# The norms between the matrix products of a two-block network: another order of chunks, sums, halves, loads and stores

## What was changed

- `CHUNKS`: (3, 0) comes ahead of (2, 1); pieces 4 to 7 behind a norm are done by halves too, as a second group, and the turns are placed anew.
- VectorE's part of a norm is written out per kind (`into_layer`, `between_layers`, `at_the_end`): sums of half 1 and products with the gain stand where the code stood waiting for a root; the wait for the root is in `chunk`. ScalarE takes chunk 1 ahead of the root of half 1.
- The later chunks come one at a time after more pieces (yields 1, 2, 4, 5).
- The loads of x ahead of the first norm go by four column parts; the norms' gains and biases are loaded by a side of their own, `norm_weights`, in the next product.
- The squares of a block's sums in the last product of a layer are taken two blocks later; the result is stored by SyncE, not ScalarE, in the order of `RESULT`.
- At the start 14 more products of zeros follow the first transposes, and the first weight piece is converted after the first two chunks of x. The state-space branch's turned lower halves begin three pieces later.

```diff
+LOWER_FIRST = 5
-WARM = 8
+WARM, WARM_ON = 8, 14
-CHUNKS = ((0, 0), (1, 0), (0, 1), (1, 1), (2, 0), (2, 1), (3, 0), (3, 1))
+CHUNKS = ((0, 0), (1, 0), (0, 1), (1, 1), (2, 0), (3, 0), (2, 1), (3, 1))
+RESULT = (0, 1, 4, 5, 2, 3, 6, 7)
...
     def edge_into(n, b):
-        for q in range(HALVED):
-            b.halved[q] = ("begin", n)
-        for m, at in enumerate(((0, 0), (3, 0), (0, 1), (2, 1), (3, 1), (4, None), (5, None))):
+        for q in range(2 * HALVED):
+            b.halved[q] = ("begin", n, q // HALVED)
+        for m, at in enumerate(((0, 0), (2, 0), (0, 1), (1, 1), (3, 1), (5, 0), (7, 0))):
             b.turns[at] = (n, m + 1)
...
         b = block(weight_at(i["w_out"][0], j * BLK, BLK), KT, KT, BLK, "sum", ("mix",), j, True)
+        if j == 0:
+            beside(b, "norm_weights", 0, at=2)
...
                 beside(b, "sum_begins", 1, at=12)
+                beside(b, "norm_weights", 1, at=16)
...
# TensorE
         def at_start():
...
             pe.wait_ge(*start.dve["zeros"])
-            for _ in range(WARM):
-                pe.matmul(bank[7][:, 0:P], drained[:, 1, 0, 0:P], drained[:, 1, 0, 0:P], start=True, stop=True)
+            zeros(WARM)
             turn_input(0)
+            zeros(WARM_ON)
             yield
...
         def turned_lower():
...
-                    yield 2 + 3 * n + t
+                    yield LOWER_FIRST + 3 * n + t
...
# ScalarE
             for k in range(8):
-                if k % 2 == 0:
+                if k >= 2 and k % 2 == 0:
                     convert(k // 2)
                 act.wait_ge(*start.pe["turned", k])
                 high(4 + k % 4, 4 * (k // 2), k % 2).then_inc(*start.act("hi", k))
+                if k == 1:
+                    convert(0)
...
         def sum_begins(n):
...
-                for t in range(NT):
-                    act.dma_start(total[:, t, :], rows(i["x"][0])[:, t, :]).then_inc(*load[1]("total"))
+                for c in range(NB):
                     yield
-                    yield
-                rows_of = ("ln1_g", "ln1_b")
+                    cols = slice(c * BLK, (c + 1) * BLK)
+                    act.dma_start(total[:, :, cols], rows(i["x"][0])[:, :, cols]).then_inc(*total_in("total"))
+                yield
+                yield
+                act.wait_ge(*total_in["total"])
...
+        def norm_weights(n):
+            if n == 0:
+                act.wait_ge(*merge.pe["o_turned", 7])
+                act.wait_ge(*drain_dve[start_of["ssd_branch", NB - 1].number])
+            else:
+                act.wait_ge(*edge.dve["y", 0, 7])
+            for to, name in ((ln_g, ("ln1_g", "ln2_g")[n]), (ln_b, ("ln1_b", "ln2_b")[n])):
+                act.dma_start(to, row_of(i[name][0], D)).then_inc(*load[1]("ln", n))
+                yield
+                yield
...
             if n >= 2:
-                squares(0)
+                squares(0, NB - 2)
+                squares(0, NB - 1)
             one_over_root(0)
             if n < 3:
                 take(0)
             if n >= 2:
-                squares(1)
+                squares(1, NB - 2)
+            if n < 3:
+                take(1)
+            if n >= 2:
+                squares(1, NB - 1)
             one_over_root(1)
             if n == 3:
-                for m, (c, t) in enumerate(CHUNKS):
-                    act.wait_ge(*edge.dve["y", n, m])
-                    cols = slice(c * BLK, (c + 1) * BLK)
-                    act.dma_start(rows(out[0])[:, t, cols], total[:, t, cols]).then_inc(*out_done(n - 1, m))
                 return
-            take(1)
             take(2)
             take(3)
             yield 1
             take(4)
+            yield 2
             take(5)
-            yield 2
+            yield 4
             take(6)
...
+                    if b.kind == "sum" and b.info[0][0] == "rest" and b.info[1] >= 2 and q == 0:
+                        squares_of(blocks[b.number - 2])
...
# VectorE
+            def into_layer():
+
+                taken(ends[0], 0)
+                statistics(0)
+                mean(0)
+                chunk(0)
+                chunk(1)
+                taken(ends[0], 1)
+                low(0)
+                statistics(1)
+                mean(1)
+                low(1)
+
+            def between_layers():
+
+                third, fourth = ends
+                gain(NB - 3, 0)
+                taken(third, 0)
+                taken(fourth, 0)
+                gain(NB - 3, 1)
+                mean(0)
+                gain(NB - 2, 0)
+                chunk(0)
+                chunk(1)
+                taken(third, 1)
+                low(0)
+                taken(fourth, 1)
+                low(1)
+                gain(NB - 1, 0)
+                mean(1)
+                gain(NB - 2, 1)
+
+            def at_the_end():
+
+                third, fourth = ends
+                gain(NB - 3, 0)
+                gain(NB - 3, 1)
+                taken(third, 0)
+                taken(fourth, 0)
+                gain(NB - 2, 0)
+                mean(0)
+                gain(NB - 1, 0)
+                taken(third, 1)
+                chunk(0)
+                gain(NB - 2, 1)
+                chunk(1)
+                chunk(4)
+                taken(fourth, 1)
+                chunk(5)
+                mean(1)
+                gain(NB - 1, 1)
+                for m in (2, 3, 6, 7):
+                    chunk(m)
...
# SyncE, after the last weights
+        for m in RESULT:
+            c, t = CHUNKS[m]
+            cols = slice(c * BLK, (c + 1) * BLK)
+            sp.wait_ge(*edge.dve["y", 1 + LAYERS, m])
+            sp.dma_start(rows(out[0])[:, t, cols], total[:, t, cols]).then_inc(*result_out(m))
+        sp.wait_ge(*result_out.now)
```

More of the change, by code:

```diff
@@ L440, in emit @@
     gate_in = tally("gate_in", 16)
+    total_in = tally("total_in", 16)
     columns_in = tally("columns_in", 16)
@@ L449, in emit @@
     out_done = tally("out_done", 16)
+    result_out = tally("result_out", 16)
     start = stage("start")
@@ L627, in at_start, with zeros @@
         def at_start():
+            def zeros(n):
+                for _ in range(n):
+                    pe.matmul(bank[7][:, 0:P], drained[:, 1, 0, 0:P], drained[:, 1, 0, 0:P], start=True, stop=True)
             pe.wait_ge(*start.dve["zeros"])
-            for _ in range(WARM):
-                pe.matmul(bank[7][:, 0:P], drained[:, 1, 0, 0:P], drained[:, 1, 0, 0:P], start=True, stop=True)
+            zeros(WARM)
             turn_input(0)
+            zeros(WARM_ON)
             yield
@@ L904, in tensor @@
         stages = {"start": at_start, "shared": ssd_shared, "ssd": ssd_group, "lower": turned_lower,
-                  "gla_begin": nothing, "gla": gla_head, "heads_o": turn_heads_o, "sum_begins": nothing,
+                  "gla_begin": nothing, "gla": gla_head, "heads_o": turn_heads_o, "sum_begins": nothing, "norm_weights": nothing,
                   "edge": nothing, "skew": nothing, "latents": latents, "grouped": grouped,
@@ L930, in factor_ready @@
                 pe.wait_ge(*start.dve["lo", q + 1])
-            begins = b.halved.get(0, ("", 0))
+            begins = b.halved.get(0, ("", 0, 0))
             if begins[0] == "begin" and q % 2 == 0:
@@ L1298, in sum_begins @@
                 act.wait_ge(*edge.dve["lo", 0, 7])
[L1299 to L1308, removed]
             for t in range(NT):
@@ L1311, in sum_begins, with squares @@
                 A(total[:, t, :], total[:, t, :], ACT.Copy, scale=ALPHA).then_inc(*total_up.act("scaled", n, t))
-        def edge_stage(n):
[L1315 to L1321, removed]
+        def norm_weights(n):
[8 more added lines that the diff above has]
+                yield
+        def edge_stage(n):
+            def squares(t, j):
+                act.wait_ge(*edge.dve["sum", n, j, t])
+                act.wait_ge(*post.act.now)
+                A(junk[:, t * BLK:(t + 1) * BLK], total[:, t, j * BLK:(j + 1) * BLK], ACT.Square,
+                  accum_out=sq2[:, t, j:j + 1]).then_inc(*post.act("square", n - 2, j, t))
             def take(m):
@@ L1369, in edge_stage @@
             take(4)
+            yield 2
             take(5)
-            yield 2
+            yield 4
             take(6)
+            if n:
+                send(0, 5)
+            yield 5
             take(7)
             if n:
-                yield 3
-                send(0, 6)
                 send(1, 7)
-                yield 4
                 for t in range(NT):
+                    yield 6 + t
                     if t:
@@ L1382, in edge_stage @@
                     A(junk, total[:, t, :], ACT.Square, accum_out=hs[:, t, :]).then_inc(*edge.act("square", n, t))
-                yield 5
+                yield 8
                 root_of(edge, (n, "hs"), flat(hs))
@@ L1528, in scalar @@
         stages = {"start": at_start, "shared": ssd_shared, "ssd": ssd_group, "lower": turned_lower,
```

(61 more changed lines are left out.)

## What the kernel has to compute

```python
x = layer_norm(ALPHA * x + mix, ln1_g[l], ln1_b[l])                        # edge 0
x = layer_norm(ALPHA * x + squared_relu_mlp(x, w_up[l], w_down[l]), ln2_g[l], ln2_b[l])   # edge 1
...
h = _rms_norm(x, g_pre)                    # start of a layer of the second block
proj = jnp.einsum('bsd,de->bse', h, w_in)
...
y = jnp.einsum('bse,ed->bsd', jnp.concatenate([o_a, o_b, o_c], axis=-1), w_out)
return x + _rms_norm(y, g_post)            # edge 2 (between the layers), edge 3 (the end)
```

## Where the time went without the edit

| | |
|---|---|
| time, median of 3 runs | 2962.7 us (2957.05 to 2965.86) |
| time of the profiled execution | 2953.14 us |
| its span | 2951.7 us |
| PE busy | 2896.1 us (98%) |
| DVE busy | 1773.6 us (60%) |
| ACT busy | 1486.1 us (50%) |
| DMA, mean | 214 GB/s |
| chain that ended last: PE, DVE, DMA, ACT | 92%, 3%, 2%, 2% |

### One profiled run, no edit

How to read it: one execution, slowest core, us unless ns; L and a number is a source line. 1 busy time by engine, 2 the same in 40 slices (tenths; PEclk the granted TensorE clock), 3 DMA queues, 4 the chain that set the end, 5 groups by cost and what they waited for, 6 DMA issues and landing times.

```text
span 2951.7 us, 34802 instructions
## 1 busy us (share of the span) xinstructions
PE 2896.1 (98%) x13580; PEld 2403.7 (81%) x13580; DVE 1773.6 (60%) x2275; ACT 1486.1 (50%) x2061; POOL 81.8 (3%) x126
## 2 busy tenths in 40 slices
PE   9999999999999999999999999999899999899998
PEld 7888888888888788787888888888788888688887
DVE  5566666666655565566655555555666646566546
ACT  5456666666545564443443434434455445545544
POOL 0000000000000000000000000000000010000010
PEclk9999999999999999999999999999999999999999
DMA  7756766666766667864665655656476676576675
GB/s 235 255 180 236 235 229 224 231 227 227 254 228 234 213 230 240 291 223 135 229 201 177 200 172 197 202 164 213 142 256 209 206 222 227 170 227 216 218 219 168
DMA packets 329443, 632.07 MB, mean 214 GB/s; under 512 B 27741, under 2 KB 47005, under 8 KB 327998
## 3 DMA queue, kind: packets, MB, share of 16 engines
q1 hardware_dynamic: 269824, 508.23, 53.3%
q10 hardware_dynamic: 46702, 77.46, 8.0%
q0 software_dynamic: 12752, 44.15, 4.3%
HBM read 580.06 MB, written 49.69 MB: 213 GB/s over the span
## 4 chain that ended last, share of the span: by engine, by line
PE 92%; DVE 3%; DMA 2%; ACT 2%; issue 1%; ACTq 0%; DVEq 0%; SPq 0%
PE bank L981 28%; PE bank L983 28%; PE bank L982 28%; PE bank L614 2%; DVE w_lo L1637 1%; PE bank L835 1%; DMA raw<-in_w_gla_branch 1%; PE bank L851 1%; PE bank L708 1%; DMA raw<-in_w_in 1%; ACT w_hi L1013 1%; PE bank L843 0%; PE bank L824 0%; ACT arena L1334 0%; PE bank L682 0%
## 5 line engine op out<-in xcount | busy, mean ns | idle before, releaser
L1637 DVE TENSOR_TENSOR w_lo<-raw,w_hi 128x1024 fp32r<-128x1024 f32 (+1 forms) x980 | 1158.9, 1206 | 701.7 <-ACT w_hi L1013 689.8
L981 PE MATMUL bank<-w_lo,x_hi 128*128 128x512 f32 (+2 forms) x3888 | 1534.4, 395 | 19.7 <-DVE x_lo L1949 9.7
L983 PE MATMUL bank<-w_hi,x_lo 128*128 128x512 f32 (+2 forms) x3888 | 1513.0, 389 | 0.0
L982 PE MATMUL bank<-w_hi,x_hi 128*128 128x512 f32 (+2 forms) x3888 | 1511.9, 389 | 0.0
L1013 ACT ACTIVATE w_hi<-raw 128x1024 fp32r<-128x1024 f32 (+1 forms) x980 | 993.9, 1044 | 699.8 <-PE bank L983 253.4
L981 PEld LDWEIGHTS bank<-w_lo,x_hi 128*128 128x128 f32 x3888 | 733.2, 189 | 173.5 <-DVE x_lo L1949 11.9
L983 PEld LDWEIGHTS bank<-w_hi,x_lo 128*128 128x128 f32 x3888 | 732.9, 188 | 151.7
L982 PEld LDWEIGHTS bank<-w_hi,x_hi 128*128 128x128 f32 x3888 | 733.6, 189 | 147.2 <-issue 2.9
L1018 ACT ACTIVATE x_hi<-bank 128x512 fp32r<-128x512 f32 (+1 forms) x104 | 57.2, 588 | 291.9 <-PE bank L614 291.9
L1642 DVE TENSOR_TENSOR x_lo<-bank,x_hi 128x512 fp32r<-128x512 f32 (+1 forms) x104 | 67.0, 676 | 165.5 <-ACT x_hi L1018 165.5
L2293 POOL DMA_DIRECT2D proj<-stage x60 | 43.0, 717 | 2586.8 <-DVE stage L2168 1652.6
(11 more groups left out here) (219 smaller groups left out, 1282.7 us busy)
## 6 DMA issues: line engine op xcount, KB each, us to landing
raw<-in_w_in SPq DMA_DIRECT2D x496, 512.0 KB, 5.0
raw<-in_w_up SPq DMA_DIRECT2D x128, 512.0 KB, 4.0
raw<-in_w_down SPq DMA_DIRECT2D x128, 512.0 KB, 4.5
raw<-in_w_out SPq DMA_DIRECT2D x96, 512.0 KB, 4.8
raw<-in_w_ssd_branch SPq DMA_DIRECT2D x64, 512.0 KB, 5.6
proj<-stage POOLq DMA_DIRECT2D x60, 512.0 KB, 5.6
arena<-proj ACTq DMA_DIRECT2D x50, 512.0 KB, 4.8
raw<-in_w_gla_branch SPq DMA_DIRECT2D x32, 512.0 KB, 5.5
```

The lines of the kernel that those rows point to most:

```text
L981: pe.matmul(o, x_hi[:, xk, tokens(t)], w_lo[:, r, k, 0:b.n], start=a, stop=False)
L982: pe.matmul(o, x_hi[:, xk, tokens(t)], w_hi[:, r, k, 0:b.n], start=False, stop=False)
L983: op = pe.matmul(o, x_lo[:, xk, tokens(t)], w_hi[:, r, k, 0:b.n], start=False, stop=z_)
L1637: TT(w_lo[:, p % SPLIT_RING, 0:b.per, 0:b.n], raw[:, p % RAW_RING, 0:b.per, 0:b.n], w_hi[:, p % SPLIT_RING, 0:b.per, 0:b.n].bitcast(F32), ...
```

## Measured

Run time went down by 1.4%.

The changed kernel takes 2918.89 us (median of 4 runs, 2916.6 to 2921.33) against 2959.88 us for the kernel before on the same chip: a ratio of 0.9863, 95% interval [0.9845, 0.988], 36 to 46 us less. The two profiled executions differ by less, 2953.14 against 2919.98 us (spans 2951.7 and 2918.7, 33.0 us), since the profiled execution of before was quicker than all four timed ones and that of the changed kernel 1.1 us above its median.

A forecast was written before the change was run, and what follows sets the result against it. TensorE was taken to set the end, so only its standing, slow start and tail could shrink. The terms made about 19 us, counted as 15 off 2962.7: 2947.5 us, range 2938 to 2958.

The forecast's parts named there:

- What bounds the kernel: Whole span: TensorE works 98% of it; only its standing, slow start and what follows its last product can shrink.
- the first wait: At the norms: last sum, statistics, root, first chunk stay a dependent chain; reordering saves 1.5, 3 and 5 us behind it.
- The clock: Read 0.90 in the first 35 us, 0.93 to 0.95 at two norms; lower-clock products counted within the start's 2 us.
- The discount from 19 to 15 us: Whole sum: waits overlap and some only move to the next semaphore, so 15 us are counted of about 19.
- The start (2 us): First 35 us: zeros fill a wait and first products no longer run at the lower clock, about 2 us back.
- the end (2.5): After the last product: stores on idle SyncE as chunks get ready, third block's sum taken earlier, 2.5 us go.
- The state-space branch's turned lower halves, begun later (2 us): State-space branch: turning the lower halves later gives about 2 us back.
- The loads of x beside the gate branch, in parts (3 us): Gate branch: loading x in parts, gain and bias vectors moved behind the burst, gives about 3 us.
- The risk named: Behind norms: late, bursty weight buffers delay conversions, some 8 us lost per norm, ending near 2973 us; slower had chance 0.05.

## Afterwards

### Why the prediction was right in direction and much too small

The forecast was 2947.5 us, 15 us less than 2962.7 (which is 2947.7); measured were 2918.89 us, 41 less. The terms of its sum make 19 us, the profiled executions differ by 33.0, and nearly all of what was missed, 13.8 us, is at the three norms: 9.5 us were forecast there and 23.3 measured.

The main cause of the gain is that TensorE no longer stands in front of a later chunk's turn (the transposition of 512 normed columns of one half of the tokens), nor runs at half the clock behind it. With only the second four pieces (of 256 weight rows) behind a norm done by halves, and the chunks and their turns placed anew, the kernel before became 14.9 us faster (0.9948, interval 0.9933 to 0.9962); with only this taken back the changed kernel became 20.8 us slower. Halving and the new places of the turns were always changed together, so their shares are not shown.

- *What bounds the kernel.* TensorE, and the gain can only come from its waits, its slow start and the end: right in the main, but products ran at half clock at the norms too. Its products take the same time to a tenth wherever it does not wait (the MLP: 555.8 us in both).
- *"At the norms the first wait is a chain of dependent steps that stays; the reordering takes only the waits behind it: 1.5, 3 and 5 us."* This is the step that failed. In the first two norms TensorE had products of the other half and did not wait for the first chunk's turn at all. Its longest waits there, 3.05 and 4.25 us, were for the turn of the seventh chunk, which stood in its order ahead of products that did not need it; by an estimate from the trace, 3.1 of the 4.25 us were stood with those products ready. Between the layers there was a first wait, 3.43 us, and it did not stay: in the changed kernel, where the sums come earlier, it is 0.98. The seventh chunk's wait there was 3.46 us. The three norms gave 5.6, 7.8 and 9.9 us, of which 15.7 us are standing and 7.6 us products that ran faster.
- *The clock.* The forecast priced the half clock at the start and put it at nothing at the norms, though it named the 0.93 to 0.95 there. Behind each of the three waits for the seventh chunk, 8 to 11 products followed by 0.43 in place of 0.23 us, some 2 us each time, at a granted clock of 0.50. With that wait filled by idle products of the identity, about as long as the wait, the kernel before became 0.19% faster (interval 0.08 to 0.29%), though the turn came no earlier.
- *The discount from 19 to 15 us, since some waits will only move to the next semaphore.* Some did: the first layer's projections behind the norm take 1.4 us more, with a new wait of 1.3 us for a drained bank. But at the norms the parts add up to more than each alone: 14.7 us for the second four pieces by halves with their turns, 4.2 for all else, 23.3 together. The first alone leaves a wait of 3.1 us ahead of the second block, for the root of half 1 (the factor of the norm that all its chunks need); in the changed kernel, whose sums come earlier, it is 0.28.
- *The start (2 us) and the end (2.5).* 2.1 and 2.6: right, and by the steps named. Products of zeros fill the wait, so the first products follow each other by 0.23 us, where they followed by 0.43 before. Eight stores issued by SyncE start before the last product ends: 1.8 us of the end's gain lie behind the last chunk, 0.8 ahead of it.
- *The state-space branch's turned lower halves, begun later (2 us).* 0.7. The wait for the loaded halves (2.1 us) went; waits for the `x_lo` of the chunk before rose from 1.4 to 2.6 us.
- *The loads of x beside the gate branch, in parts (3 us).* 5.8: the mechanism was right, the size not. 3.9 us are standing that went, 1.9 products that ran faster. With the loads put back alone that stretch took 267.6 us against 262.7, so they are worth 4.9 of it.
- *The risk named,* that weight buffers come back later and in bursts when pieces 4 to 7 are halved: the profile does not show it. In the changed kernel TensorE's waits for a converted weight are 0.3 us in the whole span, as before.
- *What stays open.* The medians differ by 41 us and the traces by 33. One execution of the changed kernel with the halves taken back was 11 us longer than its three others and showed 8.9 us of waits for drained banks in the layers' projections; that executions of the kernel before differ in the same way is possible, and not shown.

### What to carry to other kernels

Before pricing a wait, find in the timeline of the engine that stands *which* instance it is and whether the work behind it needs what it waits for: here a transposition stood in the engine's order two pieces ahead of its use, and halving those pieces with the turns moved was the largest part of the gain. Look behind each wait of TensorE for what the clock loses there, too. And test such parts together as well as alone: one took away a wait that the other left.

### What the runs showed of the hardware

The granted clock fell behind shorter stands than I had thought of, and not behind every one. In the changed kernel, shortly ahead of the norm between the layers, TensorE's timeline reads:

```profile
2481.19 0.39 PE L994 MATMUL bank<-w_hi,x_lo 128*128 128x512 f32 x1
2483.51 0.50 PE L992 MATMUL bank<-w_lo,x_hi 128*128 128x512 f32 x1 [1.93 <-DVE arena L2322]
...
2484.95 0.63 PE L994 MATMUL bank<-w_hi,x_lo 128*128 128x512 f32 x1
2485.38 0.63 PE L992 MATMUL bank<-w_lo,x_hi 128*128 128x512 f32 x1
```

It stood once, for 1.93 us, for a drained bank; about 1 us later the products follow by 0.43 us, until 2487.9, when they are back at 0.23. The granted clock is 0.51 from 2484.5 to 2487.9 and 1.00 behind. In the kernel before, a stand of 3.43 us ahead of the first chunk's turn between the layers was followed by products at 0.23 us: the length of a stand alone does not tell. The two spacings are 1.9 to 1, near the two to one of the levels 1.2 and 2.4 GHz. The Trainium skill, page "TensorE: Matmul & The Clock Gate", section "What's actually happening", has the array's clock in one of these two states, by how busy TensorE has been; the trace agrees as to the two levels, with granted clocks of 0.51 and 1.00 and 0.43 and 0.23 us for products of 512 columns.

A product of two plain float32 tiles of 128x128 took 0.22 us at a granted clock of 1.00 (36 in 8.04 us) and is two records in the trace, about as long as one of 512 columns in the rounded type (0.23 us). The Trainium skill, page "FP8 and Floating Point Precision", section "TensorE Precision Notes", gives true FP32 four passes through the array; a 128-column product that takes about as long as one of 512 columns agrees with it.
